# Weight halves interleaved element by element, and row pairs at fixed byte addresses, in a float32 trunk kernel

## The chip, the cores and the metric

The kernel runs on one core of one Trainium2 chip. The metric is device microseconds of one execution. The kernel before has a median of 1523.7 us over 3 runs (1522.82 to 1524.02).

## The reference, cut to what matters

One inference step of a decoder layer for 256 prompt tokens and 8 sample tokens, 264 rows together, that share all weights. In outline:

```
h = rmsnorm(x, norm_mix)
parts = split(h @ w_in)                       # u, b_gate, c_gate, q/k/v of 3 head groups, gate_a, gate_b
branch_a = (b_gate * causal_dwconv(c_gate * u)) @ w_conv_out
branch_b = merged dilated-window attention(q, k, v) @ w_attn_out
x = x + (sigmoid(gate_a) * branch_a + sigmoid(gate_b) * branch_b) @ w_out
h = rmsnorm(x, norm_ffn)
up, gate = split(h @ w_ffn_in)
x = x + (silu(causal_dwconv(gate) + b) * up) @ w_ffn_down
y = rmsnorm(x, norm_final)
```

The model width is 2048, the FFN width 5632, and all of it is float32. The outputs are y for both token groups and the updated key, value and convolution states.

## The kernel before, in words

Everything is kept feature by token: a tensor has 128 features on the partitions, then a row number kt (feature block), then 264 tokens. A matmul takes a 128x128 block of weights as the stationary operand and one row of 264 float32 values as the moving operand, and adds into one of four PSUM banks.

To keep float32 accuracy with operands of the shorter type float32r, each operand is split in a rounded half ("hi") and the rest ("lo"), and each product is three matmuls: hi rows with hi weights, lo rows with hi weights, hi rows with lo weights (L971, L972, L973). The activations' halves are h_hi and h_lo (normalised input), f_hi and f_lo (the FFN product), and ab, att and t for the smaller products.

The weights pass through a ring of four slots. SyncE loads 512 KB chunks into `raw` (two blocks of 128 by 512). For each chunk ScalarE writes the hi half (L366, `hi`), VectorE subtracts and writes the lo half (L581, `lo`), and TensorE runs the chunk (`chunk`, from L960): four PSUM tiles m, two blocks k, three matmuls each, 24 in all. When it is done, TensorE frees the slot (`slots_free`). ScalarE and VectorE work three chunks ahead of TensorE. There are 504 chunks: 360 take rows of h, 88 rows of f, 32 rows of t, 16 of ab and 8 of att. Eight chunks in a row (12 or 10 in the FFN's second product) make a group, after which the four PSUM banks are emptied. In chunk s of a group the rows are kt = 2s and 2s+1.

Every matmul reads its row from the last token to the first and writes PSUM in the same order (`backwards`); only the program's first chunk reads forward.

Where things lie in a partition's memory: tensors are placed one behind another by `place`. A row of 264 floats is 1056 bytes, 4 x 256 + 32, and rows of one tensor follow without a gap, so the address of row kt modulo 256 moves on by 32 with each row. In the built program h_hi begins at byte 65664 and h_lo, f_hi, f_lo, t_hi and t_lo at other addresses, all 128 modulo 256. Hence in chunk s of a group the two rows begin at 128 + 64s and 160 + 64s modulo 256, and hi and lo at the same: 128 and 160 in chunk 0, 192 and 224 in chunk 1, 0 and 32 in chunk 2, 64 and 96 in chunk 3, then again. The attention rows are the exception: att_lo begins at 0. The halves of the weights, w_hi (byte 32896) and w_lo (49280), are separate tensors; a block that is loaded is 512 bytes without gaps in each partition.

```
raw = place("raw", [P, RING, 2, GW])
w_hi = place("w_hi", [P, RING, 2, GW], F32R)
w_lo = place("w_lo", [P, RING, 2, GW], F32R)
h_hi = place("h_hi", [P, KT, T], F32R)
h_lo = place("h_lo", [P, KT, T], F32R)
f_hi = place("f_hi", [P, TILES * PAIRS_A, T], F32R)
f_lo = place("f_lo", [P, TILES * PAIRS_A, T], F32R)
```

The order of the work is written out by hand in one program for each engine; no planner changes it. GpSimd does small work: at the start it makes base_mix and base_ffn (its last step raises `base_ready` to 2) with tap_tmp as scratch, and before the attention it gathers the sample tokens' q, k and v into sgath (L1218).

Of the kernel before, what the change touches and what calls it, by code (L numbers as in the profile page):

```python
# [25 lines left out]
F32R = mybir.dt.float32r  # L26
# [4 lines left out]
P = 128  # L31
# [10 lines left out]
BATCH = 8  # L42
PAST = 256
T = SEQ + BATCH
EPS = 1e-6
THETA = 10000.0
SCALE = HEAD_DIM ** -0.5

KT = D_MODEL // P
CT = D_CONV // P  # L50
FT = D_FF // P
GW = 512
RING = 4
AHEAD = 3
TILES = GW // P
# [3 lines left out]
PAIRS_A, PAIRS_B = 6, 5  # L59
# [50 lines left out]
def trunk_program(nc, x_fm, w_in, w_conv_out, w_attn_out, w_out, w_ffn_in, w_ffn_down, params, rope_tab,  # L110
                  masks, ident_in, st_mix_in, st_ffn_in, caches, q_new, kv_new,
                  y_out, p_kv, s_kv, conv_state_out, ffn_state_out):
    with ExitStack() as ctx:
        def sem(name):
            return ctx.enter_context(nc.semaphore(name))
# [4 lines left out]
        cursor = [base]  # L120

        def place(name, shape, dt=F32, at=None):
            off = cursor[0] if at is None else at
            n = size[dt] * int(np.prod(shape[1:]))
            t = nc.alloc_sbuf_tensor_at(name, list(shape), dt, offset=off)
            if at is None:
                cursor[0] = off + -(-n // 32) * 32
            return t

        raw = place("raw", [P, RING, 2, GW])  # L130
        w_hi = place("w_hi", [P, RING, 2, GW], F32R)
        w_lo = place("w_lo", [P, RING, 2, GW], F32R)
        h_at = cursor[0]
        h_hi = place("h_hi", [P, KT, T], F32R)
        h_lo = place("h_lo", [P, KT, T], F32R)
        rot_at = cursor[0]
        rot = place("rot", [P, 2, T])
        rot_r = place("rot_r", [P, 2, T])
        r = place("r", [P, T])
        r2 = place("r2", [P, T])  # L140
        part = place("part", [P, 2, T])
# [5 lines left out]
        st_ffn = place("st_ffn", [P, 2, FT, BATCH])  # L147
        base_mix = place("base_mix", [P, CT, BATCH])
        base_ffn = place("base_ffn", [P, FT, BATCH])
        tap_tmp = place("tap_tmp", [P, FT, BATCH])  # L150
        keep_mix = place("keep_mix", [P, CT, ST])
        keep_ffn = place("keep_ffn", [P, FT, ST])
        sc_a = place("sc_a", [ROWS_A, BATCH * HEADS])
# [24 lines left out]
        zb = place("zb", [P, TILES, T + 2])  # L178
        yb = place("yb", [P, TILES, T])
        att_f = place("att_f", [P, P])  # L180
        sgath = place("sgath", [P, 3, NG * HEADS * BATCH])
        srow = place("srow", [NG * HEADS * BATCH, 3, HEAD_DIM])
        end_b = cursor[0]
# [23 lines left out]
        end_d = cursor[0]  # L207

        cursor[0] = zone
        f_hi = place("f_hi", [P, TILES * PAIRS_A, T], F32R)  # L210
        f_lo = place("f_lo", [P, TILES * PAIRS_A, T], F32R)
        fz = place("fz", [P, TILES, T + 2])
        fy = place("fy", [P, TILES, T])
        ff = place("ff", [P, TILES, T])
# [34 lines left out]
        base_step, base_ready = sem("base_step"), sem("base_ready")  # L249
# [49 lines left out]
        def _(sp):  # L299
# [34 lines left out]
            for name, j in WOVEN:  # L334
                _, quad, s0 = MIX_AT[name, j]
                if name == "gate_b":
                    group(w_in, N_MODEL, GW * j + (gate_col + D_MODEL), quad, s0=s0)
                else:
                    group(w_attn_out, N_ATT, GW * j, quad, s0=s0)
# [21 lines left out]
        def _(act):  # L361
# [146 lines left out]
            def attn_out_group(j, begun):  # L508
                _, quad, s0 = MIX_AT["attn_out", j]
                his(quad, s0 + begun, s0 + N_ATT)  # L510
# [66 lines left out]
        def _(dve):  # L577
# [39 lines left out]
            def row_factor(norm):  # L617

                dve.wait_ge(sumsq_ready, norm + 1)
                dve.tensor_scalar(r2[:, :], side[:, STATS:STATS + T], 1.0 / D_MODEL, EPS, ALU.mult,  # L620
                                  ALU.add).then_inc(ms_ready, 1)
# [196 lines left out]
            def gate_b_los(j, first, last):  # L818
                _, quad, s0 = MIX_AT["gate_b", j]
                los(quad, s0 + first, s0 + last)  # L820
# [353 lines left out]
        def _(pool):  # L1174
# [38 lines left out]

            pool.wait_ge(psum_free, TILES * GROUP0["ucb"] + TILES)
            pool.wait_ge(roped, 2 * NG)
            for a in range(3):
                src = qkv[:, :, SEQ:T].rearrange("p (g a h) b -> p a g h b", g=NG, a=3)[:, a]
                pool.tensor_copy(sgath[:, a, :].rearrange("p (g h b) -> p g h b", g=NG, h=HEADS), src).then_inc(gathered, 1)  # L1218
            for g in range(NG):
                n = min(GROUPS[g][0], SEQ)  # L1220
# [3 lines left out]
            for g in range(NG):  # L1224
                rows = slice(HEADS * BATCH * g, HEADS * BATCH * (g + 1))
# [158 lines left out]
```

## Time and profile before

| | before |
|---|---|
| median of 3 runs | 1523.7 us |
| profiled execution | 1521.96 us |
| its span, first to last instruction | 1520.4 us |
| TensorE busy | 1505.6 us (99%) |
| VectorE busy | 891.6 us (59%) |
| ScalarE busy | 686.7 us (45%) |
| GpSimd busy | 77.4 us (5%) |
| DMA | 308.64 MB, mean 203 GB/s |

The time of a run is some 1.6 us more than the span of its profile. Matmuls overlap in the trace: each is shown with some 285 ns, but a new one starts every 120 ns or so. So what a matmul costs is read from the distance between starts, and what a chunk costs from the distance between the moments at which TensorE frees a slot, which show as the starts of ScalarE's next w_hi.

### The profile page before, as it was taken

Reading aid. Unit: us, or ns where it says so; the run is one execution under the profiler, and the core shown is the slowest. Engines: PE = TensorE matmul, PEld = TensorE weight load, DVE = VectorE, ACT = ScalarE, POOL = GpSimd, SP = SyncE. Lnnn points to the kernel's source line nnn. Section 1 sums busy time; section 2 is a strip of 40 time slices with the busy share of each in tenths; the row PEclk is TensorE's granted clock in tenths of the full one; section 3 lists DMA queues with packets and bytes.
Section 4 is the critical chain, followed back from the end, with each engine's and each line's share of the span. In section 5 each row is a group of like instructions: output and inputs, shape, how many; then the busy total and the mean of one; then the engine's idle time right before and its main releaser. Section 6 shows DMA issues by size and latency. Waiting matters only on the chain.

```text
span 1520.4 us, 31542 instructions
## 1 busy us (share of the span) xinstructions
PE 1505.6 (99%) x12450; PEld 1502.7 (99%) x12450; DVE 891.6 (59%) x1056; ACT 686.7 (45%) x756; POOL 77.4 (5%) x144
## 2 busy tenths in 40 slices
PE   9999999999999999999999999999999999999997
PEld 8999999999999999999999999999999999999996
DVE  8646555656666445666666565664444665656564
ACT  7444444434545344444444444443333444444452
POOL 2000001001221000100000000000000000000000
PEclk9999999999999999999999999999999999999998
DMA  7867566557788866554677776775556566665552
GB/s 278 275 184 251 175 207 214 155 153 204 226 251 251 260 180 182 169 185 161 194 253 245 237 238 215 250 247 184 180 181 181 180 180 181 181 181 191 182 178 99
DMA packets 145160, 308.64 MB, mean 203 GB/s; under 512 B 10112, under 2 KB 10240, under 8 KB 144528
## 3 DMA queue, kind: packets, MB, share of 16 engines
q1 hardware_dynamic: 139120, 268.73, 56.7%
q0 software_dynamic: 5920, 38.12, 7.5%
q8 instruction: 99, 1.62, 0.4%
q14 instruction: 21, 0.17, 0.0%
HBM read 301.39 MB, written 26.38 MB: 216 GB/s over the span
## 4 chain that ended last, share of the span: by engine, by line
PE 98%; DVE 1%; DMA 0%; SPq 0%; ACT 0%; issue 0%; DVEq 0%
PE acc L971 32%; PE acc L972 32%; PE acc L973 32%; PE side L1064 1%; PE side L1043 1%; DMA raw<-w_in 0%; DVE yg L948 0%; PE side L1055 0%; PE side L1116 0%; DVE w_lo L581 0%; PE side L1030 0%; DVE r L623 0%; PE side L1169 0%; ACT w_hi L366 0%; PE side L1002 0%; SPq L316 0%
## 5 line engine op out<-in xcount | busy, mean ns | idle before, releaser
L581 DVE TENSOR_TENSOR w_lo<-raw,w_hi 128x1024 fp32r<-128x1024 f32 x503 | 614.7, 1231 | 514.6 <-ACT w_hi L366 512.5
L366 ACT ACTIVATE w_hi<-raw 128x1024 fp32r<-128x1024 f32 x503 | 529.9, 1058 | 730.7 <-PE acc L973 680.7
L971 PE MATMUL acc<-h_hi,w_hi 128*128 128x264 f32 x2872 | 821.5, 286 | 2.1 <-DVE w_lo L581 2.0
L972 PE MATMUL acc<-h_lo,w_hi 128*128 128x264 f32 x2872 | 816.7, 284 | 0.0
L973 PE MATMUL acc<-h_hi,w_lo 128*128 128x264 f32 x2872 | 816.3, 284 | 0.0
L971 PEld LDWEIGHTS acc<-h_hi,w_hi 128*128 128x128 f32 x2872 | 539.9, 188 | 3.2 <-issue 2.7
L972 PEld LDWEIGHTS acc<-h_lo,w_hi 128*128 128x128 f32 x2872 | 540.0, 188 | 0.1
L973 PEld LDWEIGHTS acc<-h_hi,w_lo 128*128 128x128 f32 x2872 | 540.0, 188 | 0.0
L971 PE MATMUL acc<-f_hi,w_hi 128*128 128x264 f32 x704 | 200.6, 285 | 0.0
L972 PE MATMUL acc<-f_lo,w_hi 128*128 128x264 f32 x704 | 200.2, 284 | 0.0
L973 PE MATMUL acc<-f_hi,w_lo 128*128 128x264 f32 x704 | 200.1, 284 | 0.0
L973 PEld LDWEIGHTS acc<-f_hi,w_lo 128*128 128x128 f32 x704 | 132.4, 188 | 0.0
L972 PEld LDWEIGHTS acc<-f_lo,w_hi 128*128 128x128 f32 x704 | 132.3, 188 | 0.0
L971 PEld LDWEIGHTS acc<-f_hi,w_hi 128*128 128x128 f32 x704 | 132.3, 188 | 0.0
L971 PE MATMUL acc<-t_hi,w_hi 128*128 128x264 f32 x256 | 73.0, 285 | 0.4 <-DVE tf L831 0.4
L972 PE MATMUL acc<-t_lo,w_hi 128*128 128x264 f32 x256 | 72.8, 284 | 0.0
L973 PE MATMUL acc<-t_hi,w_lo 128*128 128x264 f32 x256 | 72.8, 284 | 0.0
L971 PEld LDWEIGHTS acc<-t_hi,w_hi 128*128 128x128 f32 x256 | 48.1, 188 | 0.6 <-DVE tf L831 0.6
L973 PEld LDWEIGHTS acc<-t_hi,w_lo 128*128 128x128 f32 x256 | 48.1, 188 | 0.0
L972 PEld LDWEIGHTS acc<-t_lo,w_hi 128*128 128x128 f32 x256 | 48.1, 188 | 0.0
L1291 POOL COPY keep_ffn<-fz 128x8 f32 x11 | 2.1, 191 | 700.8 <-DVE fz L893 700.8
L971 PE MATMUL acc<-ab_hi,w_hi 128*128 128x264 f32 x128 | 36.7, 286 | 0.0
(187 smaller groups left out, 869.4 us busy)
## 6 DMA issues: line engine op xcount, KB each, us to landing
raw<-w_in SPq DMA_DIRECT2D x183, 512.0 KB, 3.7
raw<-w_ffn_in SPq DMA_DIRECT2D x176, 512.0 KB, 4.3
raw<-w_ffn_down SPq DMA_DIRECT2D x88, 512.0 KB, 3.7
raw<-w_out SPq DMA_DIRECT2D x32, 512.0 KB, 4.0
s_kv<-cache POOLq DMA_DIRECT2D x16, 1020.0 KB, 8.8
raw<-w_conv_out SPq DMA_DIRECT2D x16, 512.0 KB, 5.2
raw<-w_attn_out SPq DMA_DIRECT2D x8, 512.0 KB, 3.7
s_kv<-cache POOLq DMA_DIRECT2D x8, 508.0 KB, 5.0
```

The costliest lines, as they stand in the source:

```text
L366: act.activation(w_hi[:, s % RING], raw[:, s % RING], ACT.Copy).then_inc(hi_ready, 1)
L581: dve.tensor_tensor(w_lo[:, s % RING], raw[:, s % RING], w_hi[:, s % RING].bitcast(F32), ALU.subtract).then_inc(lo_ready, 1)
L971: pe.matmul(out, w_hi[:, slot, k, cols], backwards(m_hi[:, kt + k, :]), start=first and k == 0, stop=False)
L972: pe.matmul(out, w_hi[:, slot, k, cols], backwards(m_lo[:, kt + k, :]), start=False, stop=False)
L973: mm = pe.matmul(out, w_lo[:, slot, k, cols], backwards(m_hi[:, kt + k, :]), start=False, stop=last and k == 1)
L1043: mm = pe.matmul(side[:, SCORES + n * g:SCORES + n * (g + 1)], qkv[:, 12 * g + h, P * qt:P * (qt + 1)], qkv[:, 12 * g + 4 + h, 0:n], start ...
L1064: mm = pe.matmul(side[:, HEAD_OUT:HEAD_OUT + P], vtok[:, kb, (g * HEADS + h) * HEAD_DIM:(g * HEADS + h + 1) * HEAD_DIM], prob_t[:, P * b:P ...
L1291: pool.tensor_copy(keep_ffn[:, bass.ds(4 * p, 4), 0:2], fz[:, :, SEQ:SEQ + 2]).then_inc(fz_kept, 1)
```

## The change

The two weight halves become one tensor, w_split, with the halves alternating: hi of element 0, lo of element 0, hi of element 1, and so on. w_hi and w_lo are views of it with a step of 8 bytes, so a stationary block now spans 1024 bytes and every second float of them, and ScalarE and VectorE write their halves with that step (VectorE also reads w_hi with it). The rows of h and of f are laid out in pairs of 2304 bytes, 9 x 256: 1056 bytes hi, 1056 bytes lo right behind it, 192 bytes unused. The first is placed at 224 modulo 256, so that every hi row begins at 224 and every lo row at 0. In the built program the rows of h begin at 65760, w_split at 32896. The rows of ab, att and t keep their form and begin at 96 modulo 256 (att_lo at 224). To make room, tap_tmp moves onto the bytes of sgath, and GpSimd waits for `base_ready` before it writes sgath. No instruction is added, dropped or put in another place on any engine apart from that wait.

```diff
--- before.py
+++ after.py
@@ -42,6 +42,7 @@
 BATCH = 8
 PAST = 256
 T = SEQ + BATCH
+ROW_PAIR = 576
 EPS = 1e-6
 THETA = 10000.0
 SCALE = HEAD_DIM ** -0.5
@@ -127,12 +128,18 @@
                 cursor[0] = off + -(-n // 32) * 32
             return t
 
+        def place_rows(name, n):
+
+            off = cursor[0] + (224 - cursor[0]) % 256
+            cursor[0] = off + 4 * n * ROW_PAIR
+            rows = nc.alloc_sbuf_tensor_at(name, [P, n, ROW_PAIR], F32R, offset=off)
+            return rows[:, :, 0:T], rows[:, :, T:2 * T]
+
         raw = place("raw", [P, RING, 2, GW])
-        w_hi = place("w_hi", [P, RING, 2, GW], F32R)
-        w_lo = place("w_lo", [P, RING, 2, GW], F32R)
+        w_split = place("w_split", [P, RING, 2, GW, 2], F32R)
+        w_hi, w_lo = w_split[:, :, :, :, 0], w_split[:, :, :, :, 1]
         h_at = cursor[0]
-        h_hi = place("h_hi", [P, KT, T], F32R)
-        h_lo = place("h_lo", [P, KT, T], F32R)
+        h_hi, h_lo = place_rows("h_rows", KT)
         rot_at = cursor[0]
         rot = place("rot", [P, 2, T])
         rot_r = place("rot_r", [P, 2, T])
@@ -147,7 +154,6 @@
         st_ffn = place("st_ffn", [P, 2, FT, BATCH])
         base_mix = place("base_mix", [P, CT, BATCH])
         base_ffn = place("base_ffn", [P, FT, BATCH])
-        tap_tmp = place("tap_tmp", [P, FT, BATCH])
         keep_mix = place("keep_mix", [P, CT, ST])
         keep_ffn = place("keep_ffn", [P, FT, ST])
         sc_a = place("sc_a", [ROWS_A, BATCH * HEADS])
@@ -178,6 +184,7 @@
         zb = place("zb", [P, TILES, T + 2])
         yb = place("yb", [P, TILES, T])
         att_f = place("att_f", [P, P])
+        tap_tmp = place("tap_tmp", [P, FT, BATCH], at=cursor[0])
         sgath = place("sgath", [P, 3, NG * HEADS * BATCH])
         srow = place("srow", [NG * HEADS * BATCH, 3, HEAD_DIM])
         end_b = cursor[0]
@@ -207,8 +214,7 @@
         end_d = cursor[0]
 
         cursor[0] = zone
-        f_hi = place("f_hi", [P, TILES * PAIRS_A, T], F32R)
-        f_lo = place("f_lo", [P, TILES * PAIRS_A, T], F32R)
+        f_hi, f_lo = place_rows("f_rows", TILES * PAIRS_A)
         fz = place("fz", [P, TILES, T + 2])
         fy = place("fy", [P, TILES, T])
         ff = place("ff", [P, TILES, T])
@@ -1213,6 +1219,7 @@
 
             pool.wait_ge(psum_free, TILES * GROUP0["ucb"] + TILES)
             pool.wait_ge(roped, 2 * NG)
+            pool.wait_ge(base_ready, 2)
             for a in range(3):
                 src = qkv[:, :, SEQ:T].rearrange("p (g a h) b -> p a g h b", g=NG, a=3)[:, a]
                 pool.tensor_copy(sgath[:, a, :].rearrange("p (g h b) -> p g h b", g=NG, h=HEADS), src).then_inc(gathered, 1)
```

## Rows read from the trace of the kernel before

**Rows 1.** The page: span, busy time, and the chain that ended last.

```profile
span 1520.4 us, 31542 instructions
PE 1505.6 (99%) x12450; PEld 1502.7 (99%) x12450; DVE 891.6 (59%) x1056; ACT 686.7 (45%) x756; POOL 77.4 (5%) x144
...
PE 98%; DVE 1%; DMA 0%; SPq 0%; ACT 0%; issue 0%; DVEq 0%
```

**Rows 2.** The page's groups: count, busy us, mean ns; idle before, releaser.

```profile
L581 DVE TENSOR_TENSOR w_lo<-raw,w_hi 128x1024 fp32r<-128x1024 f32 x503 | 614.7, 1231 | 514.6 <-ACT w_hi L366 512.5
L366 ACT ACTIVATE w_hi<-raw 128x1024 fp32r<-128x1024 f32 x503 | 529.9, 1058 | 730.7 <-PE acc L973 680.7
L971 PE MATMUL acc<-h_hi,w_hi 128*128 128x264 f32 x2872 | 821.5, 286 | 2.1 <-DVE w_lo L581 2.0
```

**Rows 3.** Timeline of VectorE at a group's end: start us, us, instruction.

```profile
1087.03 1.13 DVE L866 TENSOR_TENSOR x<-acc,x 128x264 f32 x3
```

**Rows 4.** Timeline of ScalarE from there: start us, us, instruction, idle before.

```profile
1087.61 1.06 ACT L366 ACTIVATE w_hi<-raw 128x1024 fp32r<-128x1024 f32 x1 [1.85 <-PE acc L973]
1090.51 1.06 ACT L366 ACTIVATE w_hi<-raw 128x1024 fp32r<-128x1024 f32 x1 [1.84 <-PE acc L973]
1093.46 1.06 ACT L366 ACTIVATE w_hi<-raw 128x1024 fp32r<-128x1024 f32 x1 [1.90 <-PE acc L973]
1096.35 1.06 ACT L366 ACTIVATE w_hi<-raw 128x1024 fp32r<-128x1024 f32 x1 [1.83 <-PE acc L973]
1099.26 1.06 ACT L366 ACTIVATE w_hi<-raw 128x1024 fp32r<-128x1024 f32 x1 [1.85 <-PE acc L973]
1102.16 1.06 ACT L366 ACTIVATE w_hi<-raw 128x1024 fp32r<-128x1024 f32 x1 [1.84 <-PE acc L973]
1105.12 1.06 ACT L366 ACTIVATE w_hi<-raw 128x1024 fp32r<-128x1024 f32 x1 [1.90 <-PE acc L973]
```

**Rows 5.** Timeline of TensorE in the first group, ten matmuls in a row.

```profile
99.81 0.28 PE L972 MATMUL acc<-h_lo,w_hi 128*128 128x264 f32 x1
99.93 0.28 PE L973 MATMUL acc<-h_hi,w_lo 128*128 128x264 f32 x1
...
100.89 0.28 PE L972 MATMUL acc<-h_lo,w_hi 128*128 128x264 f32 x1
```

**Rows 6.** Windows: us, busy us (count) by engine; PEclk, DMA share, GB/s.

```profile
386.00:484.00 98.00, 98.00 (x810) 98.00 (x809) 65.50 (x67) 49.00 (x46) 20.11 (x34) 1.00 0.85 246
643.00:756.00 113.00, 112.64 (x926) 112.37 (x925) 73.59 (x87) 52.38 (x60) 2.73 (x2) 1.00 0.55 181
1017.00:1157.00 140.00, 140.00 (x1156) 140.00 (x1155) 65.49 (x67) 51.81 (x49) 0.00 (x0) 1.00 0.56 183
```

**Rows 7.** The chain that ended last, in order of time: two plain float32 pieces.

```profile
307.96 1.34 PE side L1064 x12
...
1507.59 1.79 PE side L1169 x8
```

**Rows 8.** Timeline of weight loads where TensorE had stood idle.

```profile
11.87 0.19 PEld L971 LDWEIGHTS acc<-h_hi,w_hi 128*128 128x128 f32 x1 [2.16 <-issue]
11.97 0.19 PEld L972 LDWEIGHTS acc<-h_lo,w_hi 128*128 128x128 f32 x1
12.10 0.19 PEld L973 LDWEIGHTS acc<-h_hi,w_lo 128*128 128x128 f32 x1
```

**Rows 9.** Two lines of VectorE: duration ns min/median/max.

```profile
L608 DVE TENSOR_REDUCE part<-sq x8: 2044/2100/2112, 21.3 to 740.1; 128x264 f32<-128x1056 f32 x8
L777 DVE TENSOR_REDUCE sc_a<-k_a x4: 1207/1208/1212, 399.4 to 469.7; 128x1024 f32 x4
```

**Rows 10.** Waits: us in total, times, longest us.

```profile
POOL sgath L1218 <- DVE qkv L669: 92.1, 1, 92.1
ACT w_hi L366 <- DMA raw<-w_in: 26.0, 18, 3.5
```

## The prediction

> **What bounds the kernel now.** I read the page's span and busy times first, then its chain of waits, then the groups by line, then timelines of single chunks, and last the windows of three stages. The page leaves no doubt about the engine: TensorE is busy for 1505.6 of 1520.4 us and the chain that ended last is TensorE for 98% [rows 1]. The two engines that the interleaving touches wait for it: VectorE spends 614.7 us on the lo halves with 514.6 us idle before them, ScalarE 529.9 us with 730.7 us idle, 680.7 of it until TensorE frees a slot; TensorE waits 2.1 us in front of its 2872 first matmuls of h [rows 2]. So only what changes TensorE's pace can change the time by much.
>
> That pace is not the same in every chunk, and this is the reading on which all else rests. A group of the FFN's second product begins where VectorE empties the banks [rows 3]. From there each start of ScalarE's w_hi marks the end of a chunk, since what it waited for is TensorE [rows 4]. The distances are 2.90, 2.95, 2.89, 2.91, 2.90 and 2.96 us: chunk 0, 1, 2, 3 of the group, then chunk 4 like 0 and chunk 5 like 1. All have the same 24 matmuls of the same shape, and the granted clock is 1.00 in the window around them [rows 6]. What has a period of four chunks is the address of the rows: two rows of 1056 bytes per chunk move the start by 64 modulo 256, so it returns after four chunks. Chunk 1, with rows at 192 and 224, is the dear one; chunk 2, with rows at 0 and 32, the cheap one. Within stretches without this loss, matmuls start 0.120 us apart: ten in a row from 99.81 to 100.89, nine steps in 1.08 us [rows 5]. 24 of these make 2.880 us.
>
> **The change part by part.**
>
> Row pairs at fixed addresses. The mean of the four kinds of chunk is (1099.26 - 1087.61) / 4 = 2.9125 us [rows 4]. If the fixed addresses, with the new form of the weights, take the whole address-dependent part away, a chunk costs 2.880 us. That is 0.0325 us for each of the 360 + 88 = 448 chunks that read h or f, 14.6 us in all, every one on the path. The trace has no chunk with hi at 224 and lo at 0, and none with interleaved weights, so the size is bounded by rows. On the good side the shortest steps of matmuls with a weight load each are those of plain float32, 1.34 us for 12, 0.112 us [rows 7]; 24 of them would be 2.69 us. On the bad side stands the dear chunk, 2.95 and 2.96, mean 2.955 us [rows 4]. I take 2.880, as 0.120 is the step that the trace returns to in every kind of row address, and as the cheap chunk is already within 0.01 us of it.
>
> The page "TensorE: Matmul & The Clock Gate" of the Trainium skill (Part 2, step 1) says that TensorE has two independent read ports, one for the moving operand and one for weight loads, so that a load takes nothing from the running matmul. By it the row's address would not matter and this part would be worth 0 us instead of 14.6; the period of four chunks in rows 4 speaks against it, though it can't say whether loads or rows alone cause the loss. What follows if it holds is the third case below.
>
> Interleaved weights, TensorE. The number of loads and their 128 columns stay; the step becomes 8 bytes. After an idle stretch one load follows the other by 0.10 us (11.87 to 11.97), and by 0.12 or 0.13 once matmuls stream beside them [rows 8]. So a load has 0.01 to 0.02 us of cover in a step of 0.120; what a stepped load costs above that goes on the path. The trace shows no stepped load. The nearest rows are VectorE's two reductions: 2100 ns for 1056 elements that are read 1056 bytes apart (1.99 ns each) against 1208 ns for 1024 in a row (1.18 ns), a factor of 1.69 [rows 9]. A load slowed like that takes 0.17 us, a chunk 4.08, and 503 chunks lose 588 us. On the other side is a load of unchanged price, and that is what I take, since 8 bytes is far nearer to 4 than to 1056.
>
> Interleaved weights, ScalarE and VectorE. The same 503 + 503 instructions with a step of 8 bytes in one or two operands. At an unchanged price they add nothing. At the factor 1.69 a lo half takes 0.85 us more. VectorE's busy time would then be, with as many chunks as matmuls / 24, 65.5 + 28.7 = 94.2 of 98 us in the gate stage, 73.6 + 32.8 = 106.4 of 113 in the w_out stage and 65.5 + 40.9 = 106.4 of 140 in the FFN's second product [rows 6]. That fits, just, and the lead of three chunks covers most of it; where it fails is the end of a group, where VectorE also empties the banks. One lost 0.85 us at each of the 65 groups is 55 us; I take 0.
>
> The Trainium skill's page "SBUF — State Buffer" (Door 1, the box on SBUF "cachelines") says that consecutive accesses to a 16-byte line run at full bandwidth from two per line on. A step of 8 bytes has just two, so by it the interleaving costs 0 on each engine; the one slow row that I have, with one element per line, agrees with the other half of the rule [rows 9].
>
> What is left. The 56 chunks of t, ab and att go through their eight addresses as before, in other pairs; I leave their price as it is. The first chunk still reads forward, one chunk, nothing. GpSimd's new wait stands in front of the gather into sgath, which sits 92.1 us for VectorE anyway, long after GpSimd's own sums at the start; 0 [rows 10]. Loads from memory keep form and size; where ScalarE waits for one, at most 3.5 us, the lead of three chunks (8.7 us) covers it [rows 10].
>
> The sum: 1521.96 us for the profiled execution minus 14.6 is 1507.4. That execution is 1.7 us under the median, so a median of 1509.
>
> **The rivals.**
>
> The step itself falls. The 0.120 us might be held up by loads and rows that meet each other, and not by the rows alone; weights at twice the address step move at another pace against the row, and with both at fixed places they need not meet. For it: plain float32 reaches 0.112 [rows 7], and a load alone 0.10 [rows 8]. Against it: 0.120 is returned to exactly, at all addresses, which a loss by meeting would not do. At 0.112 in all 504 chunks: (2.9125 - 2.688) x 504 = 113 us, a median of 1411. Half of that step on the 448 chunks, 0.116, gives 57.6 us and 1466.
>
> The wrong address. Here the change makes it slower: hi rows now all begin at 224, one of the two addresses of the dear chunk, and two of three matmuls read hi. If the loss belongs to that address, whatever the weights do, every chunk of h and f costs 2.955 us, 0.0425 more than the mean, +19 us and 1543. It decides as soon as the mean chunk is above 2.9125. For it speaks that 224 is dear [rows 4]; against it that lo no longer has the same address, and that the attention rows, whose lo was at a distance of 128, are too few to be read in a view.
>
> No change. The loss is tied to neither, or what the row addresses give, the stepped loads take back: 1523.7. Four chunks with a clean period [rows 4] speak against it.
>
> Stepped operands are dear. Between 55 us (VectorE, 1579) and 588 us (the loads, 2112), by the factor of rows 9.
>
> **How the numbers follow.** I give 0.56 to the forecast (its own range 1505 to 1514, chunks of 2.87 to 2.89 us), 0.13 to the falling step, 0.10 to no change, 0.11 to the wrong address and 0.10 to dear stepped operands. A measurement of this kernel tells 0.2%, 3 us, from no change. Faster is then 0.56 + 0.13 = 0.69, the same 0.10, slower 0.11 + 0.10 = 0.21. The range from 1466 to 1543 holds the forecast, no change, the wrong address and about a third of the falling step, some 0.81. Cases of both signs hold much of the chance, so the forecast's own range stands above.
>
> **What would show it.** Right: in the changed profile w_hi starts of ScalarE come 2.88 us apart in the FFN groups, with no period of four; in the w_out groups, which read t, a period remains; lo and hi halves stay near 1231 and 1058 ns; TensorE's share stays at 99%. Wrong: chunks near 2.70 (the step fell), chunks near 2.95 without a period (the address), lo halves near 2100 ns or TensorE waiting for w_lo (dear writes), or weight loads over 0.12 us apart everywhere (dear loads). If the matmul count per us is unchanged in the FFN stages, the addresses were not the cause.

## The result, and the profile after

The changed kernel takes 1520.5 us (median) where the kernel before, run beside it on the same chip, takes 1522.8: a ratio of 0.9984, with a 95% interval of 0.9977 to 0.9990. It is faster by 2.2 us. The forecast was 14.6 us. The profiled execution of the changed kernel took 1522.08 us, 1.5 above its median, and is shown here. Two of its 19 executions were slow, at 7040.0 and 1620.8 us, and are left out of the ratio.

The page, the lines that answer to [rows 1]: span, busy time by engine, the chain that ended last by engine and by line.

```profile
span 1520.5 us, 31558 instructions
...
PE 1503.9 (99%) x12450; PEld 1500.1 (99%) x12450; DVE 895.7 (59%) x1056; ACT 752.0 (49%) x756; POOL 76.2 (5%) x144
...
PE 96%; DVE 2%; DMA 2%; ACT 0%; issue 0%; SPq 0%; DVEq 0%
PE acc L979 31%; PE acc L978 31%; PE acc L977 31%; DMA raw<-w_in 1%; DVE w_split L587 1%; DMA raw<-w_conv_out 1%; PE side L1070 1%; PE side L1049 1%; ACT w_split L372 0%; DVE yg L954 0%; DVE part L614 0%; PE side L1061 0%; PE side L1122 0%;
```

TensorE still sets the end. Its busy time fell by 1.7 us (1505.6 to 1503.9), and ScalarE's rose by 65.3 us. The page's groups, as in [rows 2] (the matmul of w_hi and h_hi is now line 977, that of w_hi and h_lo 978, that of w_lo and h_hi 979):

```profile
L372 ACT ACTIVATE w_split<-raw 128x1024 fp32r<-128x1024 f32 x503 | 595.9, 1190 | 666.3 <-PE acc L979 613.2
L587 DVE TENSOR_TENSOR w_split<-raw,w_split 128x1024 fp32r<-128x1024 f32 x503 | 616.1, 1233 | 518.4 <-ACT w_split L372 512.7
...
L977 PE MATMUL acc<-h_rows,w_split 128*128 128x264 f32 x2872 | 816.5, 284 | 3.2 <-DVE w_split L587 2.7
```

The interleaved hi copies take 1190 ns instead of 1058; VectorE's lo halves keep their price, 1233 against 1231. TensorE's wait in front of the first matmuls of h went from 2.1 to 3.2 us.

The timeline of ScalarE in the FFN's second product, the same stretch as [rows 4] (start us, us, instruction, idle before). Each start marks the end of a chunk:

```profile
1085.86 1.19 ACT L372 ACTIVATE w_split<-raw 128x1024 fp32r<-128x1024 f32 x1 [1.72 <-PE acc L979]
1088.77 1.19 ACT L372 ACTIVATE w_split<-raw 128x1024 fp32r<-128x1024 f32 x1 [1.72 <-PE acc L979]
1091.68 1.19 ACT L372 ACTIVATE w_split<-raw 128x1024 fp32r<-128x1024 f32 x1 [1.72 <-PE acc L979]
1094.58 1.19 ACT L372 ACTIVATE w_split<-raw 128x1024 fp32r<-128x1024 f32 x1 [1.72 <-PE acc L979]
...
1109.12 1.19 ACT L372 ACTIVATE w_split<-raw 128x1024 fp32r<-128x1024 f32 x1 [1.72 <-PE acc L979]
```

The period of four is gone: every chunk has the same length. But that length is (1109.12 - 1085.86) / 8 = 2.9075 us, not 2.880. Before, the mean of the four kinds of chunk was 2.9125 us. The change made all chunks alike at almost the old mean: 448 x 0.005 = 2.2 us, the size of the measured gain. Read from the starts of all matmuls the means are 2.913 and 2.907, or 2.9 us in all, so the sum is right to within a microsecond.

A second view counts matmuls. In a window of 80 us in the second half of the FFN, where all matmuls read h, each matmul lasts 0.28 us and so touches the window if it starts in a stretch of 80.28 us; 80.28 divided by the count is the step, and 24 steps are a chunk. The columns are those of [rows 6]. The kernel before, then the changed kernel:

```profile
1260.00:1340.00 80.00, 80.00 (x661) 80.00 (x660) 47.89 (x61) 36.53 (x39) 0.68 (x4) 1.00 0.62 181
```

```profile
1260.00:1340.00 80.00, 80.00 (x663) 80.00 (x662) 47.47 (x61) 40.82 (x39) 0.68 (x4) 1.00 0.61 182
```

661 matmuls give 0.1215 us a step, 2.915 a chunk; 663 give 0.1211 and 2.906. At 0.120 there would be 669. The granted clock is 1.00 in both. This window serves for all kernels below; the count is good to one matmul, 0.004 us a chunk.

### The profile page after: what moved, and what is told of

It reads as the page before. It is cut to its first block, busy times and chain, and to the rows that moved or that the text cites. A ratio compares the mean times of both kernels' runs of the same rounds, so it can differ in the third digit from the quotient of the medians.

```text
span 1520.5 us, 31558 instructions
## 1 busy us (share of the span) xinstructions
PE 1503.9 (99%) x12450; PEld 1500.1 (99%) x12450; DVE 895.7 (59%) x1056; ACT 752.0 (49%) x756; POOL 76.2 (5%) x144
## 4 chain that ended last, share of the span: by engine, by line
PE 96%; DVE 2%; DMA 2%; ACT 0%; issue 0%; SPq 0%; DVEq 0%
PE acc L979 31%; PE acc L978 31%; PE acc L977 31%; DMA raw<-w_in 1%; DVE w_split L587 1%; DMA raw<-w_conv_out 1%; PE side L1070 1%; PE side L1049 1%; ACT w_split L372 0%; DVE yg L954 0%; DVE part L614 0%; PE side L1061 0%; PE side L1122 0%; PE side L1036 0%; DVE r L629 0%
## 5 line engine op out<-in xcount | busy, mean ns | idle before, releaser
L372 ACT ACTIVATE w_split<-raw 128x1024 fp32r<-128x1024 f32 x503 | 595.9, 1190 | 666.3 <-PE acc L979 613.2
L587 DVE TENSOR_TENSOR w_split<-raw,w_split 128x1024 fp32r<-128x1024 f32 x503 | 616.1, 1233 | 518.4 <-ACT w_split L372 512.7
L979 PE MATMUL acc<-h_rows,w_split 128*128 128x264 f32 x2872 | 820.0, 285 | 0.0
L977 PE MATMUL acc<-h_rows,w_split 128*128 128x264 f32 x2872 | 816.5, 284 | 3.2 <-DVE w_split L587 2.7
L978 PE MATMUL acc<-h_rows,w_split 128*128 128x264 f32 x2872 | 817.1, 284 | 0.0
L977 PEld LDWEIGHTS acc<-h_rows,w_split 128*128 128x128 f32 x2872 | 554.4, 193 | 4.6 <-issue 4.1
L979 PEld LDWEIGHTS acc<-h_rows,w_split 128*128 128x128 f32 x2872 | 557.2, 194 | 0.0
L978 PEld LDWEIGHTS acc<-h_rows,w_split 128*128 128x128 f32 x2872 | 555.8, 194 | 0.1
L979 PE MATMUL acc<-f_rows,w_split 128*128 128x264 f32 x704 | 201.0, 286 | 0.0
L978 PE MATMUL acc<-f_rows,w_split 128*128 128x264 f32 x704 | 200.3, 284 | 0.0
L977 PE MATMUL acc<-f_rows,w_split 128*128 128x264 f32 x704 | 199.2, 283 | 0.0
L979 PEld LDWEIGHTS acc<-f_rows,w_split 128*128 128x128 f32 x704 | 136.6, 194 | 0.0
L978 PEld LDWEIGHTS acc<-f_rows,w_split 128*128 128x128 f32 x704 | 136.2, 194 | 0.0
L977 PEld LDWEIGHTS acc<-f_rows,w_split 128*128 128x128 f32 x704 | 135.9, 193 | 0.0
L977 PE MATMUL acc<-t_hi,w_split 128*128 128x264 f32 x256 | 73.2, 286 | 0.5 <-DVE tf L837 0.5
L978 PE MATMUL acc<-t_lo,w_split 128*128 128x264 f32 x256 | 72.8, 284 | 0.0
L979 PE MATMUL acc<-t_hi,w_split 128*128 128x264 f32 x256 | 72.8, 284 | 0.0
L977 PEld LDWEIGHTS acc<-t_hi,w_split 128*128 128x128 f32 x256 | 49.8, 195 | 0.7 <-DVE tf L837 0.7
L978 PEld LDWEIGHTS acc<-t_lo,w_split 128*128 128x128 f32 x256 | 50.0, 195 | 0.0
L979 PEld LDWEIGHTS acc<-t_hi,w_split 128*128 128x128 f32 x256 | 49.7, 194 | 0.0
```

The source lines that it names most:

```text
L372: act.activation(w_hi[:, s % RING], raw[:, s % RING], ACT.Copy).then_inc(hi_ready, 1)
L587: dve.tensor_tensor(w_lo[:, s % RING], raw[:, s % RING], w_hi[:, s % RING].bitcast(F32), ALU.subtract).then_inc(lo_ready, 1)
L977: pe.matmul(out, w_hi[:, slot, k, cols], backwards(m_hi[:, kt + k, :]), start=first and k == 0, stop=False)
L978: pe.matmul(out, w_hi[:, slot, k, cols], backwards(m_lo[:, kt + k, :]), start=False, stop=False)
L979: mm = pe.matmul(out, w_lo[:, slot, k, cols], backwards(m_hi[:, kt + k, :]), start=False, stop=last and k == 1)
```

## The experiments

**The theories.** (A) A row that starts at another address modulo 256 than the row read before it costs TensorE time. In the kernel before the address moves by 32 after every third matmul; in the changed kernel it changes between 224 and 0 at two of three matmuls. (B) Each address has a price of its own, as the rival "the wrong address" had it, and 224 and 0 happen to lie near the mean. (C) Rows and addresses don't matter by themselves; the stepped weight loads take back what the fixed rows give, as the rival "no change" had it. In the expectations below theory 1 is (A), theory 2 puts a price on the interleaving itself, as (C) does, and theory 3 is (B) for the address 224.

| kernel | weights | rows, hi / lo modulo 256 | median us | ratio to before [95%] |
|---|---|---|---|---|
| changed | interleaved | 224 / 0 | 1520.5 | 0.9984 [0.9977, 0.9990] |
| e1 | interleaved | as before | 1520.0 | 0.998 [0.9971, 0.9989] |
| e2 | two tensors | 224 / 0 | 1537.0 | 1.0091 [1.0077, 1.0104] |
| v1 | two tensors | 64 / 64 | 1513.3 | 0.9959 [0.9935, 0.9984] |
| v1 again | two tensors | 64 / 64 | 1513.6 | 0.9958 [0.9929, 0.9987] |
| v2 | interleaved | 32 / 32 | 1508.6 | 0.9909 [0.9895, 0.9924] |
| v3 | two tensors | 32 / 32 | 1508.1 | 0.9906 [0.9892, 0.9921] |
| v4 | interleaved | 224 / 224 | 1508.5 | 0.9905 [0.9890, 0.9919] |

**e1: the interleaving alone.**

```diff
-        w_hi = place("w_hi", [P, RING, 2, GW], F32R)
-        w_lo = place("w_lo", [P, RING, 2, GW], F32R)
+        w_split = place("w_split", [P, RING, 2, GW, 2], F32R)
+        w_hi, w_lo = w_split[:, :, :, :, 0], w_split[:, :, :, :, 1]
```

> Only the weights are interleaved; the rows lie as before (1056 bytes apart, hi and lo at equal starts modulo 256). Theory 1 (the pairing: what is left in the changed kernel's chunk comes from lo rows that start elsewhere than their hi rows, 0 against 224): chunks of h and f keep a period of four, three of about 2.89 us and one near 2.96, as the t chunks of the changed kernel show (2.961, 2.891, 2.894, 2.890), mean 2.91, time within 3 us of the kernel before. Theory 2 (the interleaving itself costs each chunk a fixed amount): all four kinds lie above those of before, mean over 2.92, time over 1526.

Its window:

```profile
1260.00:1340.00 80.00, 80.00 (x663) 80.00 (x662) 47.83 (x62) 40.43 (x39) 0.68 (x4) 1.00 0.62 181
```

663 again: the interleaving alone gives as much as the whole change. The period of four stays, with another dear and another cheap chunk: from the starts of all matmuls in the trace the four kinds take 2.933, 2.890, 2.893 and 2.903 us, mean 2.905.

**e2: the rows alone.** The same two lines undone in the changed kernel.

> Only the rows are laid out in pairs, hi at 224 and lo at 0 modulo 256; the weights stay in two tensors. Theory 1 (pairing): the chunk is uniform and stays over 2.90 us, so the time is not under 1519. Theory 2 (the interleaving costs the rest): uniform chunks of 2.88 us, time near 1508. Theory 3 (the address 224 itself is dear): uniform chunks of 2.95 us, time near 1541.

Its timeline of ScalarE in the same stretch, first and ninth start, and its window:

```profile
1086.50 1.06 ACT L372 ACTIVATE w_hi<-raw 128x1024 fp32r<-128x1024 f32 x1 [1.89 <-PE acc L979]
...
1110.07 1.06 ACT L372 ACTIVATE w_hi<-raw 128x1024 fp32r<-128x1024 f32 x1 [1.89 <-PE acc L979]
```

```profile
1260.00:1340.00 80.00, 80.00 (x654) 80.00 (x653) 46.08 (x58) 35.97 (x39) 0.68 (x4) 1.00 0.59 174
```

(1110.07 - 1086.50) / 8 = 2.946 us a chunk, and 654 matmuls, 2.946 again. The rows alone make the kernel slower by 0.9%, 14 us. So (C) has its parts the wrong way round: the rows take, the stepped loads give back. (A) and (B) both stand; the number is nearest to what the expectation gave for a dear 224.

**s1 and s2: a sweep of addresses.** In one kernel the rows' start moves on by 32 after every two chunks: the rows of f with hi and lo at the same start, 224, 0, 32, 64, 96 and 128; the rows of h with lo 32 below hi, hi at 32, 64, 96 and 128. s1 has interleaved weights, s2 has them in two tensors. The diff against the changed kernel is cut to the two calls.

```diff
-        h_hi, h_lo = place_rows("h_rows", KT)
+        h_hi, h_lo = place_pairs("h_rows", KT, 32, 192, 32)
...
-        f_hi, f_lo = place_rows("f_rows", TILES * PAIRS_A)
+        f_hi, f_lo = place_same("f_", TILES * PAIRS_A, 224, 32)
```

> Interleaved weights; f rows with hi and lo at equal starts, 224, 0, 32, 64, 96, 128 for the six sets of four rows (two chunks each); h rows with lo starting 32 below hi, hi at 32, 64, 96, 128 for the four sets. Theory 1 (pairing): f chunks at 2.88 to 2.90 us at most starts, the first set (224) among them; h chunks, with unequal starts, above 2.90. Theory 3 (address 224): the first set of f is the dear one. Theory 2: none of them under 2.90.

> The same rows as in the run beside it (f: equal starts 224, 0, 32, 64, 96, 128; h: lo 32 below hi, hi at 32, 64, 96, 128), with the weights in two tensors. Theory 1 (pairing): f chunks near 2.89 at 0 and 32, where chunk 2 of the kernel before had 2.89, and dear at 224 only if 224 is dear by itself (theory 3: 2.95). Theory 2 (interleaving costs): these chunks are lower than the ones with interleaved weights at every start.

They took 1525.75 and 1522.93 us (a single run of each). The timeline of ScalarE in s1, a stretch of the FFN's second product with one chunk at 96, the two at 128 and the first of the next group, at 224:

```profile
1083.43 1.20 ACT L398 ACTIVATE w_split<-raw 128x1024 fp32r<-128x1024 f32 x1 [1.69 <-PE acc L1006]
1086.31 1.20 ACT L398 ACTIVATE w_split<-raw 128x1024 fp32r<-128x1024 f32 x1 [1.68 <-PE acc L1006]
1089.27 1.20 ACT L398 ACTIVATE w_split<-raw 128x1024 fp32r<-128x1024 f32 x1 [1.76 <-PE acc L1006]
1092.23 1.17 ACT L398 ACTIVATE w_split<-raw 128x1024 fp32r<-128x1024 f32 x1 [1.76 <-PE acc L1006]
1095.11 1.17 ACT L398 ACTIVATE w_split<-raw 128x1024 fp32r<-128x1024 f32 x1 [1.71 <-PE acc L1006]
```

The same of s2, the two chunks at 224 and the first at 0:

```profile
1089.42 1.06 ACT L398 ACTIVATE w_hi<-raw 128x1024 fp32r<-128x1024 f32 x1 [1.82 <-PE acc L1006]
1092.36 1.06 ACT L398 ACTIVATE w_hi<-raw 128x1024 fp32r<-128x1024 f32 x1 [1.88 <-PE acc L1006]
1095.29 1.06 ACT L398 ACTIVATE w_hi<-raw 128x1024 fp32r<-128x1024 f32 x1 [1.88 <-PE acc L1006]
1098.18 1.06 ACT L398 ACTIVATE w_hi<-raw 128x1024 fp32r<-128x1024 f32 x1 [1.83 <-PE acc L1006]
```

With equal starts nearly every chunk is 2.88 us, in either form of the weights: ten of twelve, 0.120 us a matmul. The exception is 2.96 us at 128 with interleaved weights, and 2.94 and 2.93 at 224 with plain ones. The windows, where h is read with lo 32 below hi, s1 first:

```profile
1260.00:1340.00 80.00, 80.00 (x658) 80.00 (x658) 47.48 (x61) 39.76 (x38) 0.68 (x4) 1.00 0.62 184
```

```profile
1260.00:1340.00 80.00, 80.00 (x660) 80.00 (x659) 47.73 (x61) 36.08 (x39) 0.68 (x4) 1.00 0.63 184
```

658 and 660 matmuls are 2.928 and 2.919 us a chunk. By address, from the starts of all matmuls: 2.907, 2.907, 2.934 and 2.956 in s1, 2.934, 2.918, 2.906 and 2.933 in s2. No chunk with unequal starts comes to 2.88. That is (A). Of (B) a piece remains: one address is dear even with equal starts, and which one depends on the form of the weights.

Both can be seen in the kernel before, whose weights are plain. Timeline of TensorE in its FFN's second product, the first and the thirteenth matmul of a chunk with rows at 192 and 224, then of the next chunk, with rows at 0 and 32:

```profile
1125.27 0.29 PE L971 MATMUL acc<-f_hi,w_hi 128*128 128x264 f32 x1
...
1126.75 0.29 PE L971 MATMUL acc<-f_hi,w_hi 128*128 128x264 f32 x1
```

```profile
1128.22 0.28 PE L971 MATMUL acc<-f_hi,w_hi 128*128 128x264 f32 x1
...
1129.67 0.29 PE L971 MATMUL acc<-f_hi,w_hi 128*128 128x264 f32 x1
```

Twelve steps take 1.48 us in the first and 1.45 in the second. By the starts of all matmuls of h and f, the chunk at 0 and 32 has steps of 0.120 us except behind the first matmul of each new row (0.1215 to 0.122 and 0.121): a loss at the change of address. The chunk at 192 and 224 has steps of 0.122 to 0.124 throughout, like the chunks at 224 in s2 (0.122 to 0.123): a loss at the address itself.

**s3: other unequal starts.** s1 with lo 32 above hi in f, hi from 128 to 32, and lo 128 above hi in h; weights interleaved.

```diff
-        h_hi, h_lo = place_pairs("h_rows", KT, 32, 192, 32)
+        h_hi, h_lo = place_pairs("h_rows", KT, 160, 96, 32)
...
-        f_hi, f_lo = place_same("f_", TILES * PAIRS_A, 224, 32)
+        f_hi, f_lo = place_pairs("f_rows", TILES * PAIRS_A, 128, 0, 32)
```

> Interleaved weights; f rows with lo 32 behind hi, hi at 128, 160, 192, 224, 0 and 32 for the six sets (two chunks each), the fourth set being the changed kernel's 224 and 0; h rows with lo 128 away from hi, hi at 160, 192, 224 and 0. Theory 1 (unequal starts cost): every chunk over 2.890 us, the fourth set of f at 2.908 as in the changed kernel. Rival (only some addresses cost): several chunks at 2.880 us.

It took 1524.98 us (a single run). The timeline of ScalarE around the two chunks with hi at 128:

```profile
1087.27 1.17 ACT L398 ACTIVATE w_split<-raw 128x1024 fp32r<-128x1024 f32 x1 [1.74 <-PE acc L1006]
1090.18 1.18 ACT L398 ACTIVATE w_split<-raw 128x1024 fp32r<-128x1024 f32 x1 [1.74 <-PE acc L1006]
1093.11 1.18 ACT L398 ACTIVATE w_split<-raw 128x1024 fp32r<-128x1024 f32 x1 [1.75 <-PE acc L1006]
1096.04 1.17 ACT L398 ACTIVATE w_split<-raw 128x1024 fp32r<-128x1024 f32 x1 [1.75 <-PE acc L1006]
1098.95 1.17 ACT L398 ACTIVATE w_split<-raw 128x1024 fp32r<-128x1024 f32 x1 [1.74 <-PE acc L1006]
```

2.91, 2.93, 2.93, 2.91: with lo 32 above hi every other address costs what 224 and 0 cost in the changed kernel, 2.907 by the starts of all matmuls. At a distance of 128 it is 2.906 to 2.940. So with interleaved weights 224 and 0 are not an unlucky choice of addresses; the distance between them is. With plain weights 224 is unlucky as well (s2).

**v2 and v4: equal starts in the whole kernel.** v4 is the changed kernel with lo moved to 224 as well; v2 has both at 32. Rows are 1280 bytes apart in two tensors, and a few small tiles move to make room; their lines are cut here.

```diff
-            off = cursor[0] + (224 - cursor[0]) % 256
-            cursor[0] = off + 4 * n * ROW_PAIR
-            rows = nc.alloc_sbuf_tensor_at(name, [P, n, ROW_PAIR], F32R, offset=off)
-            return rows[:, :, 0:T], rows[:, :, T:2 * T]
+            out = []
+            for half in ("hi", "lo"):
+                off = cursor[0] + (ROW_AT - cursor[0]) % 256
+                cursor[0] = off + 4 * n * ROW
+                rows = nc.alloc_sbuf_tensor_at(f"{name}_{half}", [P, n, ROW], F32R, offset=off)
+                out.append(rows[:, :, 0:T])
+            return out
```

> The same, with interleaved weights and all rows at 32 modulo 256. Theory 1: the same pace, 2.880 us for each chunk of h and f, time near 1508 plus what the slower writes of ScalarE (1190 for 1058 ns) cost in waits, 0 to 3 us. Rival (the interleaving costs pace): chunks over 2.88 us.

> The changed kernel with interleaved weights as before it; hi rows stay at 224 modulo 256, lo rows move from 0 to 224 too (rows 1280 bytes apart, hi and lo in two tensors). If unequal starts of the rows read one after the other are what holds a chunk of the change at 2.908 us: 2.880 us a chunk of h and f, 448 x 0.034 = 15 us under the kernel before, about 1508 us. If 224 itself is a dear address, as it was for equal starts with plain weights (2.935 us a chunk): 2.935, 448 x 0.021 = 9.4 us over the kernel before, about 1532 us.

The timeline of ScalarE in v4, first and ninth start of a stretch of the FFN's second product, and its window:

```profile
1074.55 1.17 ACT L377 ACTIVATE w_split<-raw 128x1024 fp32r<-128x1024 f32 x1 [1.71 <-PE acc L984]
...
1097.59 1.17 ACT L377 ACTIVATE w_split<-raw 128x1024 fp32r<-128x1024 f32 x1 [1.71 <-PE acc L984]
```

```profile
1260.00:1340.00 80.00, 80.00 (x669) 80.00 (x668) 51.13 (x66) 40.84 (x41) 0.68 (x4) 1.00 0.60 178
```

(1097.59 - 1074.55) / 8 = 2.880 us, and 669 matmuls. The kernel takes 1508.5 us beside 1523.2 of the kernel before, 14.7 us less. The hi rows stand where the change put them; moving the lo rows from 0 to 224 brought the 14.6 us that the forecast had counted. v2 comes to the same, 1508.6. The window lies in chunks of h, so the 2.88 us of the sweep did not belong to the FFN's second product, where alone the sweep had equal starts.

**v3: the same rows without the interleaving.** v2 with the two weight tensors of the kernel before.

> Hi and lo rows all at 32 modulo 256, weight halves in two tensors as in the kernel before: the kernel with interleaved weights and these rows (1508.6 us) but for the form of the weights. If the rows' equal starts alone make the gain and the interleaving gives nothing beside them: 2.880 us a chunk of h and f, ScalarE's hi copies back at 1058 ns, and a time within 0.2% of 1508.6 us. If the interleaving still gives what it gave alone (0.2%): about 1511.6 us. If it takes something, through the longer copies: about 1506 us.

Its window and the line of its hi copies on the page:

```profile
1260.00:1340.00 80.00, 80.00 (x669) 80.00 (x668) 50.54 (x66) 38.01 (x40) 0.68 (x4) 1.00 0.61 179
```

```profile
L377 ACT ACTIVATE w_hi<-raw 128x1024 fp32r<-128x1024 f32 x503 | 530.0, 1058 | 717.3 <-PE acc L984 674.3
```

1508.1 us: with all rows at 32, the interleaving gives and takes nothing that can be measured, and ScalarE is back at 1058 ns. At other equal starts it does matter: at 224 a chunk is 2.934 us with plain weights (s2) and 2.880 with interleaved ones (v4).

**v1 twice: equal starts at 64, plain weights.** v3 with ROW_AT = 64, run on two occasions.

> Rows of h and f all with hi and lo starting at 64 modulo 256, 1280 bytes apart; weights in two tensors, not interleaved. Theory 1 (a row that starts elsewhere than the row before it costs, and nothing else does): all 448 chunks that read h or f take 2.880 us, the pace saves (2.914 - 2.880) x 448 = 15 us, time near 1508. Rival (the sweep's 2.880 us belongs to the FFN's second product, where the engines beside TensorE do little, and not to the rows): h chunks stay at 2.90 or more and the time over 1517.

> The kernel with plain weights and all rows at 64 modulo 256 once more. Its twelve runs lay between 1510 and 1532 us, a wider spread than any other kernel here showed. If that came from the kernel (its waits near the start), the spread comes again and the median is about 1513 us. If it came from the chip on that occasion: all runs within 0.2%, at 1509 to 1512 us, as the profiled one was (span 1509.4 us).

Here (A) alone fails. Both times the median was near 1513.5 and the runs lay between 1510 and 1532 us, while those of v2, v3 and v4 lay within 3 us. The spread belongs to the kernel. The windows of the two profiled executions in the first stage, where the same instructions read the same addresses; the first occasion, then the second:

```profile
80.00:160.00 80.00, 80.00 (x669) 80.00 (x668) 42.79 (x40) 36.68 (x40) 1.45 (x3) 1.00 0.68 214
```

```profile
80.00:160.00 80.00, 80.00 (x651) 80.00 (x650) 42.65 (x41) 35.84 (x40) 1.44 (x3) 1.00 0.67 212
```

669 and 651 matmuls: 2.880 us a chunk in one and 80.28 / 651 x 24 = 2.960 in the other, with the same program. In the trace of the second the slow pace first shows in the seventh chunk, after a pause; the next chunk, after another pause, is at 0.120, and from the chunk after that, behind a third pause, the steps alternate between 0.120 and 0.127 us through all remaining groups of the stage, some 190 us. Once there it stays, into the beginning of the next stage. The first trace has this pace too, in 34 chunks, 24 of them the chunks of h just before and between the attention's; the second has it in 102, and the 68 more account for 5.4 of the 6.5 us between the two spans (1509.4 and 1515.9). The traces of v3 and v4 have it in none. So at this address two paces are possible, and which one holds seems to be set at a pause. A fixed price of the address would not do that; a meeting of two streams, rows and loads, would, but no run measures one.

**c1: fewer columns.** v1 with the matmuls of the FFN's second product, first half, moving 256 columns in one group and 128 in the next, so that part of that product is left out.

```diff
-                        ready=f_ready, counts=[pair0 + s // 2 + 1 for s in range(n)])
+                        ready=f_ready, counts=[pair0 + s // 2 + 1 for s in range(n)],
+                        n_col=(SEQ, SEQ // 2)[k] if half == "a" else T)
```

> The kernel with equal starts and plain weights, where the FFN's second product in its first half (48 chunks) moves only 256 columns in the groups 0 and 2 and only 128 in the groups 1 and 3; so part of that product is left out. It shows what holds the step of 0.120 us. If the length of the row does: 256 columns give 0.107 to 0.117 us a step, chunks of 2.56 to 2.80 us. If the weight load does: 256 columns stay at 0.120 us and 2.88 us, and 128 columns too. With 128 columns a load that needs 0.10 to 0.11 us by itself shows as chunks of 2.5 to 2.7 us.

Its windows in a group of 256 columns and in one of 128:

```profile
1015.00:1040.00 25.00, 25.00 (x215) 25.00 (x214) 11.58 (x10) 9.11 (x10) 0.00 (x0) 1.00 0.59 190
1050.00:1075.00 25.00, 25.00 (x226) 25.00 (x226) 11.23 (x10) 9.88 (x10) 0.00 (x0) 1.00 0.61 199
```

25.28 / 215 = 0.1176 us a matmul with 256 columns, and 25.28 / 226 = 0.1119 with 128 (a single run; the starts of all matmuls give 0.1178 and 0.1117, chunks of 2.83 and 2.68 us). Neither expectation is met for 256 columns. Half the columns save only 0.006 us, so near 0.112 it is hardly the columns that hold the pace; the weight load of each step stays the same. From 256 to 264 columns the step still grows, from 0.1176 to 0.120. So with a load for each matmul the 0.120 us seem to lie within 0.01 of what the loads alone would allow; no run has the loads alone.

## Why the prediction was wrong

**The step that failed: "a chunk costs 2.880 us".** Of the mechanism the outline was right: TensorE's pace depends on the rows' addresses, the fixed rows remove the period of four, every microsecond of it is on the path, and 448 chunks are concerned. The term of the sum that was mis-sized is the price of a chunk with hi at 224 and lo at 0. It was taken as 2.880 and measured 2.9075, so a gain of 0.0325 us became one of 0.005. The argument for 2.880 was that the trace returns to 0.120 in every kind of row address. It does not: in chunks at 192 and 224 the steps average 0.123, and the ten matmuls of [rows 5] lie at the end of a chunk at 0 and 32 and the start of the next. And what the chunks of h and f in the kernel before did not have is a change of address between the hi and the lo row: there hi and lo have the same start, and only the next pair is 32 further on. The change fixes the pair, and puts unequal starts inside it. Only the attention rows had that before, 128 apart, and their chunks took 2.93 us there by the starts of all matmuls. v4 shows the rest of the sum to be right: with equal starts a chunk is 2.880 us, and the kernel gains 14.7 us.

**The rival "the wrong address".** For plain weights it is nearly what happened. e2 has chunks of 2.946 us and takes 1537 us; the rival said 2.955 and 1543. Its reason holds for plain weights, where 224 is dear even with equal starts (2.934 in s2). It fails where it says "whatever the weights do": with interleaved weights 224 is not dear (v4, s1), and the unequal pair holds the chunk at 2.907.

**The rival "no change".** It came closest in time, 1523.7 against 1520.5, by luck: it named two effects that cancel, but each with the wrong sign. Plain weights and 224 / 0 cost 14 us; interleaving brings 16 us back (1537.0 to 1520.5). With the rows of before it brings 3 us (e1), with all rows at 32 nothing (v2 beside v3).

**The falling step.** It did not come: no h or f chunk with 264 columns and a load each took less than 2.88 in any kernel, and in c1 even 128 columns took 0.1119. The 0.112 of plain float32 that spoke for it was no pace for 264 columns, as those matmuls (L1064 of [rows 7]) move 128 each:

```profile
L1064 PE MATMUL side<-prob_t,vtok x72: 270/275/275, 257.1 to 376.5; 128*128 128x128 f32 x72
```

The argument that I set against its mechanism, that a loss by meeting would not return to exactly 0.120, does not hold either: v1 has steps of 0.120 and of 0.127 with one set of addresses.

**The loads.** Interleaved loads were put at an unchanged price. v2 and v3 confirm this for rows that all start at 32: 669 matmuls and 0.03% between the medians. Elsewhere the form of the loads does matter, and in both directions: for the better at 224 and 0 (2.946 us in e2, 2.907 in the changed kernel), for the worse at equal starts of 128 (2.88 in s2, 2.96 in s1). The prediction had considered only a price of its own.

Neither form of the loads is slow by itself, as v2 and v3 are equal, and yet it decides what a pair of rows costs: between e2 and the changed kernel, which differ in nothing else, 80 us hold 654 against 663 matmuls. The Trainium skill's page "TensorE: Matmul & The Clock Gate" (Part 2, step 1) gives TensorE two independent read ports, so that loading the next weights takes no read bandwidth from the running matmul. That rule is about loads beside rows, so the period of four in [rows 4] alone did not yet speak against it; 654 against 663 does, and the measurement decides.

**ScalarE and VectorE.** VectorE's price was forecast rightly, 1233 ns. ScalarE's was not: 1190 ns instead of 1058, in e1 1191 and in v3 1058, so it is the interleaving. It hides under 666.3 us of idle time on the page, most of it until TensorE frees a slot, and v2 and v3 agree in time with and without it.

The Trainium skill's page "SBUF — State Buffer" (Door 1, the box on SBUF "cachelines") lets two consecutive accesses to a 16-byte line suffice for full bandwidth. VectorE's row agrees (1231 to 1233 ns), ScalarE's differs by 132 ns.

**What was left at nothing.** The chunks of t in the w_out groups nearly keep their mean, 2.913 us before and 2.908 after by the starts of all matmuls, in another pattern. GpSimd's wait did not show. TensorE's waits near the start grew. The windows of the first 36 us, before and after:

```profile
0.00:36.00 36.00, 32.54 (x242) 32.01 (x242) 28.70 (x36) 27.82 (x41) 9.56 (x19) 1.00 0.82 291
```

```profile
0.00:36.00 36.00, 31.47 (x229) 30.61 (x230) 28.04 (x34) 27.76 (x40) 8.26 (x19) 1.00 0.81 278
```

TensorE is busy 1.1 us less there, behind VectorE and transfers of w_in. The profiled execution lies 1.5 us over the median, so this is no fixed part of the change. In the same stretch TensorE is busy 30.19 us in v4 and 31.43 in e1, with interleaved weights, but also 31.33 and 31.05 in v1's second trace and in e2, with plain ones. Whether the longer hi copies make such waits more frequent stays open.

**Open.** What inside TensorE makes unequal starts cost time, why the dear address with equal starts is 224 with plain and 128 with interleaved weights, and what selects the pace in v1 are not settled. That loads and rows meet is the reading that fits e2 beside the changed kernel, the dear address that moves with the form of the weights, and v1; no run measures it directly. Distances other than 32 and 128 between starts were not run.

## What to carry to other kernels

Where TensorE sets the time and every matmul comes with a weight load, look at the distance between matmul starts chunk by chunk, and give the rows that are read one after the other the same start modulo 256; here that was worth 0.9%, and v3 does it with the weights as they were. Try more than one start: 32 was steady in either form, 64 with plain weights was not, and 224 with plain and 128 with interleaved weights were dear. Try such a layout as a pair with the other operand's layout, since each edit alone measured -0.2% and +0.9% and both together -0.2%. A price read from one arrangement (2.880 us at equal starts) is not the price of another that the trace has never shown, however near it looks.

## What the runs showed of the hardware

- Moving rows of 1056 bytes with equal starts modulo 256 run, but for the cases below, at 0.120 us a matmul of 264 columns with a weight load each, 2.88 us for 24; unequal starts (32 above, 32 below, 128 apart) took 2.89 to 2.96 us for 24, never 2.88.
- With equal starts one address in the sweep was dear: 224 with plain weights (2.934 us), 128 with interleaved ones (2.96). At 224 with interleaved weights it was 2.880 (v4).
- One program at one set of addresses ran at 2.880 or at 2.960 us a chunk, the latter steadily for 190 us (v1, 64 with plain weights).
- A matmul of 128 columns with a load costs 0.1119 us, one of 256 columns 0.1176 (c1, a single run).
- An 8-byte step cost ScalarE, in the operand it writes, 132 ns on 1058; VectorE, which also reads one operand with that step, 2 ns on 1231.
